# Mixer banks, product order and the first weight request rearranged in a streaming-encoder block

### Which function is being tuned?

```python
# x: (8, 4096, 1024), mem: (8, 256, 1024), one layer
x = x + 0.5 * rms_norm(swiglu(rms_norm(x, ffn1_pre_g), ffn1_w_in, ffn1_w_out), ffn1_post_g)   # D_FF 2816
h = rms_norm(x, mix_pre_g)
q, k, v, g_out, f_low, p_in, xq, gates = jnp.split(h @ w_in, idx, axis=-1)
...
o = gla_chunked(q, k, v, log_a)                    # 64-frame chunks, 4 heads, state 128 x 256 a head
o = rms_norm(o, gla_norm_g)
y_a = (o * jax.nn.silu(g_out)) @ w_up_gla
y_b = multiscale_pool(p_in, w_pool, pool_scale) @ w_up_pool
y_c = memory_cross_attention(xq, rms_norm(mem, mem_norm_g), w_mem_kv) @ w_up_xattn   # 4 heads, softmax over 256
gt = jax.nn.sigmoid(gates)                         # three gates of 1024 channels
merged = gt[0] * y_a + gt[1] * y_b + gt[2] * y_c
x = x + rms_norm(merged @ w_o, mix_post_g)
x = x + 0.5 * rms_norm(swiglu(rms_norm(x, ffn2_pre_g), ffn2_w_in, ffn2_w_out), ffn2_post_g)
x = rms_norm(x, final_g)
```

### What was edited?

The second x half-tile is transposed after chunks 2 and 3, two blocks each, in place of four after chunk 1. GpSimd waits for the landing of x blocks 0 to 2 (it waits on block 2) ahead of its first weight request. In the mixer the scores of block 1 go to banks 6 and 7 and stand ahead of pool products 2 and 3, with their later users changed to match; ScalarE copies the transposed probabilities of block 0 ahead of pool evacuation 3. From n = 16 on `up_gate(n + 1)` stands ahead of `up_map(n)`. ScalarE takes the square of the next stage's block 3 in step 5 of the state loop, and gate sigmoid 10 ahead of the norms of the second half of the heads.

```diff
             if kv:
-                return {1: (0, 1, 2, 3)}.get(i, ())
+                return {2: (0, 1), 3: (2, 3)}.get(i, ())
...
+                    if i == 0:
+                        pool.wait_ge(*x_fill(0, 2))
                     if i == 2:
                         pool.wait_ge(*x_fill(1, 3))
...
                 project(4, wp, 1, "p", 1)
+                prev_freed(6)
+                prev_freed(7)
+                scores(1, 6, 7)
                 pe.wait_ge(dve_done, V["la", u, 2])
                 project(0, wp, 2, "p", 2)
-                after("p", u, 0)
-                prev_freed(6)
-                scores(1, 3, 6)
                 pe.wait_ge(dve_done, V["la", u, 3])
                 project(5, wp, 3, "p", 3)
...
                 project_t(4, wv, 0, "v", 0, 0)
-                prev_freed(7)
-                project_t(7, wv, 1, "v", 1, 0)
+                after("p", u, 0)
+                project_t(3, wv, 1, "v", 1, 0)
                 read_memory(0, 2)
...
-                probs_t(1, 3)
+                probs_t(1, 6)
...
-                after("v", u, 1, 0)
                 project(7, wk, 0, "k", 0)
                 read_memory(1, 6)
                 after("av", u, 0)
+                after("v", u, 1, 0)
                 scores(3, 2, 3)
...
                 for n in range(10, 24):
-                    up_gate(n)
+                    if n <= 16:
+                        up_gate(n)
+                    if 16 <= n < 23:
+                        up_gate(n + 1)
                     up_map(n)
...
                 pooled(2, 0)
-                exps(1, 3, 6)
+                exps(1, 6, 7)
+                probs(0, 1)
                 pooled(3, 5)
-                probs(0, 1)
                 value(0, 0, 4)
-                value(1, 0, 7)
+                value(1, 0, 3)
                 attended(0, 2)
                 exps(2, 0, 1)
                 value(2, 0, 5)
-                probs(1, 3)
+                probs(1, 6)
...
                     gate_sigmoid(2 * c - 5)
-                pre(nx, un, 3)
+                    if c == 5:
+                        pre(nx, un, 3)
+                gate_sigmoid(10)
                 head_rstd(1)
                 rstd_x(nx, un, 0, 4, 0)
-                for n in range(10, 24):
+                for n in range(11, 24):
...
-                largest(1, 3, 6)
+                largest(1, 6, 7)
```

### What did one profiled run look like?

The page is one execution under the profiler, slowest core; times in us unless marked ns, Lnnn a source line. Parts: engine busy times, 40 slices in busy tenths (PEclk is TensorE's granted clock), DMA queues, the critical chain, the costliest instruction groups (busy, mean ns, idle before and its releaser), DMA issues.

```text
span 3279.0 us, 47373 instructions; the slowest of 8 cores (3262.1 to 3279.0 us)
## 1 busy us (share of the span) xinstructions
PE 3170.7 (97%) x16192; PEld 1485.2 (45%) x16192; DVE 1328.8 (41%) x1897; ACT 1282.8 (39%) x2473; POOL 382.4 (12%) x520
## 2 busy tenths in 40 slices
PE   6999989999999999999999999999999999999998
PEld 3444434444444444444444444444444444444443
DVE  2215545512421556542241256563233125656313
ACT  4115637422411564641241254553133127373313
POOL 0002103000000212200000030300000003030000
PEclk9999999999999999999999999999999999999999
DMA  9998993677533333332362333432254242423223
GB/s 213 192 232 190 203 239 104 174 186 176 176 125 123 139 129 123 119 113 103 107 215 84 129 128 127 138 124 102 77 175 153 74 151 104 161 103 142 84 84 135
DMA packets 76121, 463.63 MB, mean 141 GB/s; under 512 B 9072, under 2 KB 9328, under 8 KB 32240
## 3 DMA queue, kind: packets, MB, share of 16 engines
q0 software_dynamic: 52992, 354.84, 37.8%
q1 hardware_dynamic: 22896, 105.76, 9.0%
HBM read 446.28 MB, written 72.35 MB: 158 GB/s over the span
## 4 chain that ended last, share of the span: by engine, by line
PE 84%; DVE 5%; issue 3%; ACT 3%; DMA 3%; POOL 0%; DVEq 0%; ACTq 0%; SPq 0%; POOLq 0%
PE ps L529 82%; PE ps L535 1%; DMA wscr<-wring 1%; DVE uT L1571 1%; ACT uT L1262 1%; DMA wring<-w_in 1%; DMA y<-xres 1%; DMA wring<-up_gla 1%; DVE nmax L1577 1%; DMA xres<-x 1%; DVE state L1657 1%; ACT dump L1079 1%; DVE satmp L1674 0%; DVE uT L1732 0%; DVE uT L1587 0%
## 5 line engine op out<-in xcount | busy, mean ns | idle before, releaser
L529 PE MATMUL ps<-hT,wring 128*128 128x512 bf16 x8704 | 1947.6, 381 | 1.6 <-ACT hT L1060 1.4
L529 PEld LDWEIGHTS ps<-hT,wring 128*128 128x128 bf16 x8704 | 846.4, 98 | 1016.0 <-issue 38.9
L529 PE MATMUL ps<-wring,uT 128*128 128x512 bf16 x3328 | 723.2, 379 | 0.0
L1490 DVE TENSOR_TENSOR uT<-satmp,ps 128x512 bf16<-128x512 f32 x352 | 241.9, 687 | 914.4 <-PE ps L529 864.3
L1121 ACT ACTIVATE satmp<-ps 128x512 f32<-128x512 f32 x352 | 210.0, 598 | 849.3 <-PE ps L529 849.1
L529 PEld LDWEIGHTS ps<-wring,uT 128*128 128x128 bf16 x3328 | 325.1, 98 | 389.3
L503 POOL DMA_DIRECT2D wring<-wscr x307 | 163.1, 531 | 2303.2 <-PE ps L529 2138.3
L1072 ACT ACTIVATE dump<-ps 128x512 bf16<-128x512 f32 x192 | 114.9, 599 | 457.4 <-PE ps L529 454.1
L1436 DVE TENSOR_TENSOR ybuf<-ps,gbuf 128x512 f32<-128x512 f32 x192 | 132.2, 691 | 397.4 <-ACT dump L1072 394.3
L1369 ACT ACTIVATE satmp<-ps 128x512 f32<-128x512 f32 x192 | 112.4, 594 | 266.0 <-PE ps L529 234.9
L529 PE MATMUL ps<-ybuf,wring 128*128 128x512 bf16 (+1 forms) x544 | 132.7, 385 | 31.3 <-DVE ybuf L1698 20.4
(11 more groups left out here) (116 smaller groups left out, 1872.2 us busy)
## 6 DMA issues: line engine op xcount, KB each, us to landing
wring<-wscr POOLq DMA_DIRECT2D x245, 1024.0 KB, 5.9
wscr<-wring SPq DMA_DIRECT2D x47, 1024.0 KB, 14.7
wring<-w_in POOLq DMA_DIRECT2D x35, 1024.0 KB, 18.5
wring<-wscr POOLq DMA_DIRECT2D x28, 768.0 KB, 4.5
wring<-wscr POOLq DMA_DIRECT2D x34, 512.0 KB, 4.3
xres<-x SPq DMA_DIRECT2D x32, 512.0 KB, 7.9
y<-xres SPq DMA_DIRECT2D x32, 512.0 KB, 5.8
wring<-w_out POOLq DMA_DIRECT2D x8, 1024.0 KB, 14.6
```

The costliest lines, as they stand in the source:

```text
L529: return pe.matmul(out, lhsT=lhsT, rhs=rhs, start=start, stop=stop)
L1490: dve.tensor_tensor(out=uT[:, j, h * U:(h + 1) * U], in0=satmp[:, i % 2, :], in1=psb[(base + 2 * (i % 3) + 1) % 8][:], op=ALU.mult).then_i ...
```

### How fast was the old version?

| | before |
|---|---|
| time, median of 3 runs | 3276.89 us (3275.16 to 3280.95) |
| profiled execution | 3280.66 us |
| its span, slowest core | 3279.0 us (cores 3262.1 to 3279.0) |
| TensorE busy | 3170.7 us, 97% |
| VectorE, ScalarE, GpSimd busy | 41%, 39%, 12% |
| mean DMA rate | 141 GB/s |
| TensorE idle in 281 to 400 us, the first mixer | 119.00 - 112.06 = 6.9 us, DMA share 1.02 |
| TensorE idle in 400 to 480 us, across the end of the first mixer | 80.00 - 69.13 = 10.9 us, DMA share 1.00 |

### What was predicted before the run?

TensorE, 97% busy, was taken to bound the kernel nearly everywhere. 9 us from the start plus 27 from the mixers made 36, less a few for reappearing waits: 33 us, so 3244 us, range 3233 to 3260 us.

### Faster or slower?

Run time went down by 1.1%.

| | before | after |
|---|---|---|
| time, median | 3277.42 us (4 runs) | 3244.93 us (4 runs) |
| ratio, 95% interval | | 0.9894 (0.988 to 0.9907) |
| span, slowest core of the profiled execution | 3279.0 us | 3246.1 us |
| spans of the eight cores | 3262.1 to 3279.0 us | 3226.2 to 3246.1 us |
| TensorE busy | 3170.7 us | 3161.1 us |

The medians are 32.5 us apart; the ratio says 1.06% faster. TensorE's busy time fell too, by 9.6 us with the same 16192 products: part of them had run at half the clock.

A forecast was written before the change was run, and what follows sets the result against it.

The forecast's parts named there:

- The start: Kernel start: x some 6 us earlier, first products at about 21 us, next slab limiting near 34 us; 8 to 10 us.
- The scores' wait: Mixer: the scores' wait for the pool evacuation, 10.3 us over 8, should vanish.
- Half of the 9.3 us behind the copies of probabilities: Mixer: of TensorE's 9.3 us in 15 waits for copied probabilities, about half should go.
- The gated output: Mixer: eight more matmuls, 1.9 us in each of 7 mixers, take about 13 of 20.4 us of waits.
- The first mixer: First mixer: counts for little; with DMA engines full, what TensorE saves it would wait for weights instead.
- The strongest way to the other side: Late weights start TensorE some 5 us later, first mixer gives nothing, state loop eats scores' gain: about 3283 us; slower 0.03.

The follow-up runs named there:

- the tail's change alone: Kernel before with only gate product n + 1 ahead of map n from 16, square and sigmoid 10 moved: mean core 3249.0 us, ratio 0.9929.
- the start's alone: Kernel before with only first weights held for three x blocks and second half-tile transposed after chunks 2 and 3: mean core 3260.1 us.
- the front's alone: Kernel before with only block 1's scores earlier in banks 6 and 7 and copies of probabilities ahead: mean core 3262.6 us, ratio 0.9972.

### Why was the prediction right, and where its steps were not?

The main cause of the 32.5 us is the tail of the mixer, where TensorE waits for the gated output: a shorter wait and, behind it, a clock that no longer falls. Below, the mean core is the mean span of the cores that kept a granted clock of 0.990 or above. With the tail's change alone it took 19.7 us less, with the start's alone 8.6 us less, with the front's alone 6.1 us less, 34.4 us in all (3268.7 us before on the chip of these runs). The forecast of 3244 us met the measured 3244.93 us in part by luck: the waits that it took off the mixer, 28 us by its own terms (10.3 + 4.7 + 13; it wrote 27), were 18.2 in the trace (9.3 in the front, 8.9 in the tail), and the clock, 8.7 us that it did not have, made up for most of the rest.

- **The start, 8 to 10 us forecast.** Right: 8.2 us earlier at the second transposition of the cross-attention memory, 7.3 us at the first mixer, 8.6 us in the time of the start alone. The second block of x came 6.3 us earlier on the mean of the eight cores, as told, and the second slab of weights let TensorE go on at 34.7 us, where the prediction had estimated 34. But the first products came at 23.6 us, not at 21, since the held slab itself now lands last (TensorE waited 2.72 us for it on the slowest core). Without the hold, with the later transposes alone, some 6 of the 8.2 us stayed: it was mostly the transposes that paid.
- **The scores' wait, 10.3 us forecast to vanish.** It vanished in all eight mixers.
- **Half of the 9.3 us behind the copies of probabilities.** This step failed. In a late mixer the copy of block 0's probabilities is done 0.5 us earlier than before, counted from the mixer's start, while TensorE, freed of the scores' wait, is there 1.2 us earlier; so its wait for the copy grew from 0.62 to 1.27 us (10.3 us in nine waits, where it was 9.3 in fifteen). The front's waits fell by 9.3 us, not 15, and the front alone took 6.1 us less, since half clock behind the untouched tail rose from 18.8 to 24.7 us.
- **The gated output, 13 us forecast by eight matmuls a mixer.** Its term of waits was too large. The eight matmuls take 1.73 us, not 1.9: the 0.234 us of one was read from a row whose first 3.8 us ran at half the clock. And the waits fell by only 0.60 + 2.27 - 1.64 = 1.23 us a mixer, 8.9 us in all: ScalarE took gate sigmoid 10 ahead of the norms and so started VectorE's last chain later (with the norms put first again the wait was 0.79 us in place of 1.64).
- **What the sum left out: the clock.** Behind the wait of 2.27 us TensorE's granted clock fell to 1.2 GHz in 32 of 56 late mixers, counted over eight cores; behind the wait of 1.64 us it did not fall once. After the first 500 us a core was at half clock for 18.8 us before and 1.3 us after. That is 8.7 us of time in no list of waits. With TensorE's order in the tail undone in the kernel after, 23.9 us at half clock returned and 21.8 us of time were lost; 10.9 us of that are waits, the rest is clock.
- **The first mixer, forecast to count for little, as TensorE would wait for weights instead.** That exchange did not show. Between 150 and 500 us the waits for weights fell from 10.2 to 8.2 us on the mean of the eight cores, and the other waits from 7.4 to 5.1. From the start of the first mixer to that of the second the mean core took 176.5 us where it had taken 179.4, but 175.8 with the start's change alone, which moves nothing in a mixer; so what the first mixer saved by itself cannot be told from these runs.
- **The strongest way to the other side, late weights and a dearer state loop.** The late weights did come, 2.72 us of wait for the first slab, but TensorE started earlier by 4.7 us on the mean core and not later by 5. The state loop cost nothing: that wait fell from 4.4 to 3.8 us.

### What carries over to other kernels?

When an engine that bounds the kernel waits, look at the granted clock of the few microseconds behind the wait as well: here replacing waits of 0.60 and 2.27 us by one of 1.64 was worth twice what the list of waits said. A product that needs nothing from the late chain belongs in front of the one that waits; and a chain of two other engines should not have its long member (here norms between two table loads) put behind a short one that itself waits for the bounding engine. If a wait is taken away, look for the next one on the same chain before counting it: an engine that arrives earlier at a copy that is not made earlier waits there.

### What was not expected of the hardware?

The clock fell behind idle time that is short and broken: 0.60 and 2.27 us with two matmuls between them (granted clock 0.61 in the next 3.4 us), while one wait of 1.64 us left it at 1.00. It did so behind 32 of 56 such waits in the kernel before, 49 of 56 with the front's change alone and 50 of 56 with the tail's order undone; what decides that was not tried, nor whether the length of the wait or the wait ahead of it counts. The eight cores ran at a granted clock of 0.995 to 0.997 on average with all of them 97% busy.
